# Splitting the sample rows earlier and holding back four gate units of an mLSTM layer

### What does this kernel compute?

```python
def mlstm_layer(x, C0, n0, m0, chunk, norm_g, w_in, gate_bias, out_g, w_out):
    z = rmsnorm(x, norm_g) @ w_in
    q, k, v, o, ig, fg = jnp.split(z, C_SPLITS, axis=-1)
    k = k * DH_C ** -0.5
    ...
    h, C, n, m = mlstm(q, k, v, ig + bias_i, fg + bias_f, C0, n0, m0, chunk)
    h = head_rmsnorm(h, out_g) * jax.nn.sigmoid(o)
    return h @ w_out, C, n, m

# the recurrence inside mlstm, per head and step
#   C = decay * C + outer(v * w_k, k);  n = decay * n + k * w_k
#   h = (q @ C) / max(|q . n|, exp(-m))
```

### What does the change do?

- The split sample rows (q3, k3, v3) and the product row for n get memory of their own, under two of the raw weight buffers; GpSimd zeroes it. ScalarE and VectorE split the rows within the last steps of the projection's transposes.
- Only gate units 26 to 29 still run between the transposes. The other four are held back: unit 30 before the first head's numerators, unit 31 behind them, units 32 and 33 behind the last head's sums. Their weights are already split. Their evacuations, their sigmoids and the gating are cut to match.
- In the last head the sample products go ahead of the numerators.
- As the rows lie under raw weight buffers, the output projection's first two weight pairs go to the other two buffers; its last two pairs are loaded after the last query broadcast, and the next FFN's weights after the last output unit is split.

```diff
...
+        with ExitStack() as st:
+            sbuf(st, "rows_below", [P, 8, 256])
+            q3 = sbuf(st, "q3", [64, D], F32R)
+            k3 = sbuf(st, "k3", [96, D], F32R)
+            v3 = sbuf(st, "v3", [96, D], F32R)
+            pn_row = sbuf(st, "pn_row", [NB, D])
...
-        q3 = actA[0][:, :, :].rearrange("p a b -> p (a b)")[0:64, 0:D]
-        k3 = actA[1][:, :, :].rearrange("p a b -> p (a b)")[0:96, 0:D]
-        v3 = actA[1][:, :, :].rearrange("p a b -> p (a b)")[0:96, D:2 * D]
         def seq_bank(b, n):
...
+            if U_OUT1 <= u < U_OUT1 + 8:
+                return u // 2 + (2 if u < U_OUT1 + 4 else -2)
+            return u // 2
+        def in1_bank(e):
...
                 c_load(b)
-            for n in range(4):
-                load_raw(U_OUT1 // 2 + n, w_out1[:, :, 256 * n:256 * n + 256])
+            for n in range(2):
+                load_raw(U_OUT1 // 2 + 2 + n, w_out1[:, :, 256 * n:256 * n + 256])
             for b in range(NB):
                 sp.wait_ge(sem("c_added"), 2 * b + 2)
                 sp.dma_start(C_sample[0, b].rearrange("h e d -> e h d"), cs[b % CRING][:]
@@ -424,6 +437,11 @@
                     sp.wait_ge(sem(f"c_stored{n % CRING}"), 16 * (n // CRING))
                     sp.wait_ge(sem("q_mult"), 2 * (n - CRING) + 2)
                     c_load(n)
+            sp.wait_ge(sem("q_b"), 2 * NB)
+            for n in range(2):
+                load_raw(U_OUT1 // 2 + n, w_out1[:, :, 512 + 256 * n:768 + 256 * n])
+            sp.wait_ge(sem("lo_ready"), U_OUT1 + 8)
             ffn_loads(1, U_UP1, U_DN1)
...
             G.memset(sel[:, H - 1:H], 1.0).then_inc(sem("pool_set"), 1)
+            pool.wait_ge(sem("lo_ready"), U_IN1 + 30)
+            for rows_of in (q3, k3, v3):
+                G.memset(rows_of[:].bitcast(F32), 0.0).then_inc(sem("pool_set"), 1)
...
             pool.wait_ge(sem("num_sample"), NB)
-            for t in range(2):
-                a = 24 + 4 * t
-                G.tensor_tensor(z1[:, a:a + 4, :], z1[:, a:a + 4, :], z1[:, a - 8:a - 4, :], ALU.mult).then_inc(sem("o1_gated"), 1)
+            for a, b in ((24, 28), (28, 30), (30, 31), (31, 32)):
+                if a >= 30:
+                    pool.wait_ge(sem("gate_act"), a - 27)
+                G.tensor_tensor(z1[:, a:b, :], z1[:, a:b, :], z1[:, a - 8:b - 8, :], ALU.mult).then_inc(sem("o1_gated"), 1)
             ffn_pool(1, 3)
...
                 if j >= 1:
-                    split_hi(U_IN1 + 30 + j)
+                    if j < 4:
+                        split_hi(U_IN1 + 30 + j)
                     job_out(2 * j - 2)
                     job_out(2 * j - 1)
+                if j == 2:
+                    act.wait_ge(sem("pool_set"), 10)
+                    act.wait_ge(sem("jobs_out"), len(JOBS) + 2)
+                    A(q3[0:NB, :], ts1["q"][:], ACT.Copy).then_inc(sem("rows_hi"), 1)
+                if j == 4:
+                    act.wait_ge(sem("jobs_out"), len(JOBS) + 4)
+                    A(k3[0:NB, :], ts1["k"][:], ACT.Copy).then_inc(sem("rows_hi"), 1)
+                if j == 5:
+                    A(k3[64:64 + NB, :], ts1["k"][:], ACT.Copy).then_inc(sem("rows_hi"), 1)
+                if j >= 6:
+                    act.wait_ge(sem("v_weighted"), 1)
+                    A(v3[32 * (j - 6):32 * (j - 6) + NB, :], ts1["v"][:], ACT.Copy).then_inc(sem("rows_hi"), 1)
                 if j == 3:
...
-                        act.wait_ge(sem("mm_done"), U_OUT1)
-                        A(q3[0:NB, :], ts1["q"][:], ACT.Copy).then_inc(sem("rows_hi"), 1)
-                        A(k3[0:NB, :], ts1["k"][:], ACT.Copy).then_inc(sem("rows_hi"), 1)
-                        act.wait_ge(sem("v_weighted"), 1)
-                        A(v3[0:NB, :], ts1["v"][:], ACT.Copy).then_inc(sem("rows_hi"), 1)
-                        A(v3[32:32 + NB, :], ts1["v"][:], ACT.Copy).then_inc(sem("rows_hi"), 1)
-                        A(k3[64:64 + NB, :], ts1["k"][:], ACT.Copy).then_inc(sem("rows_hi"), 1)
                     v_mask(h)
+                    if h in (1, 2):
+                        split_hi(U_IN1 + 33 + h)
                     if h == 3:
-                        act.wait_ge(sem("evac1_done"), 36)
-                        A(z1[:, 24:32, :], z1[:, 24:32, :], ACT.Sigmoid).then_inc(sem("gate_act"), 1)
+                        act.wait_ge(sem("evac1_done"), 34)
+                        A(z1[:, 24:30, :], z1[:, 24:30, :], ACT.Sigmoid).then_inc(sem("gate_act"), 1)
                 if h >= 1:
...
             rsqrt_seed("h1", 1, R_I, R_T, R_B)
+            for c in (30, 31):
+                act.wait_ge(sem("evac1_done"), c + 5)
+                A(z1[:, c, :], z1[:, c, :], ACT.Sigmoid).then_inc(sem("gate_act"), 1)
...
             n_stored += 3
+            act.wait_ge(sem("mm_done"), U_OUT1)
             for h in range(H):
                 act.wait_ge(sem("mix1"), h + 1)
                 A(actA[0][:, h, :], z1[:, 8 + h, :], ACT.Copy).then_inc(sem("mix1_hi"), 1)
+            split_hi(U_OUT1 + 2)
+            split_hi(U_OUT1 + 3)
             act.wait_ge(sem("stored"), 16 * n_stored)
             for c in range(CRING):
...
             for j in range(8):
-                if j:
+                if 1 <= j < 5:
                     split_lo(U_IN1 + 29 + j)
-                in1(26 + j, 24 + j, 1.0)
+                if j < 4:
+                    in1(26 + j, 24 + j, 1.0)
                 if j == 0:
                     dve.wait_ge(sem("m_hi"), 2)
                     V.tensor_tensor(m3[32:32 + H, 0:TP], R_M[:, 0:TP], m3[0:H, 0:TP].bitcast(F32), ALU.subtract).then_inc(sem("m_lo"), 1)
+                if j == 3:
+                    rows_lo(1, "q", q3[32:32 + NB, :], q3[0:NB, :])
+                if j == 5:
+                    rows_lo(2, "k", k3[32:32 + NB, :], k3[0:NB, :])
                 if j == 4:
...
-            dve.wait_ge(sem("n_step"), 4)
-            V.tensor_reduce(s8[:, 12, :], prod[0:NB, :].rearrange("p (h d) -> p h d", h=H), AX, ALU.add).then_inc(sem("den_sample"), 1)
-            dve.wait_ge(sem("den_sample"), 1)
+            in1(30, 28, 1.0)
             for h in range(H):
                 if h + 1 < H:
                     head_exponent(h + 1)
+                if h == 0:
+                    in1(31, 29, 1.0)
+                if h in (2, 3):
+                    split_lo(U_IN1 + 32 + h)
+                if h == 4:
+                    dve.wait_ge(sem("n_step"), 4)
+                    V.tensor_reduce(s8[:, 12, :], pn_row[:].rearrange("p (h d) -> p h d", h=H), AX, ALU.add).then_inc(sem("den_sample"), 1)
                 c_update(h)
                 if h + 1 < H:
...
             V.scalar_tensor_tensor(R_I[:, TP:T], bank[4][0:H, 0:NB], 1.0 / DC, R_D[:, TP:T], ALU.mult, ALU.add).then_inc(sem("h1_var"), 1)
+            in1(32, 30, 1.0)
             newton("h1", 1, R_I, R_T, R_B)
             step(V.tensor_copy(m3[0:H, :], R_B))
             V.tensor_tensor(m3[32:32 + H, :], R_B, m3[0:H, :].bitcast(F32), ALU.subtract).then_inc(sem("h1_rstd"), 1)
+            in1(33, 31, 1.0)
...
             for j in range(8):
-                in1_unit(26 + j)
+                if j < 4:
+                    in1_unit(26 + j)
...
             pe.wait_ge(sem("m_lo"), 1)
+            def held_unit(e):
+                claim(in1_bank(e), "evac1_done", e + 3)
+                unit(U_IN1 + e, in1_bank(e), actA)
             head_m(0)
             head_s(0)
-            for h in range(H):
-                if h + 1 < H:
-                    head_m(h + 1)
-                head_num(h)
+            held_unit(30)
+            def sample_products(h):
                 if h == 0:
                     pe.wait_ge(sem("rows_lo"), 3)
                 c_outer(h)
                 q_bcast(h, 0)
+            for h in range(H):
                 if h + 1 < H:
+                    head_m(h + 1)
+                if h == H - 1:
+                    sample_products(h)
+                    q_bcast(h, 1)
+                head_num(h)
+                if h == 0:
+                    held_unit(31)
+                if h + 1 < H:
+                    sample_products(h)
                     head_s(h + 1)
-                q_bcast(h, 1)
+                    q_bcast(h, 1)
                 if h >= 2:
                     head_squares(h - 2)
...
             ins.then_inc(sem("head_ss"), 1)
+            held_unit(32)
+            held_unit(33)
...
```

More of the change, by code:

```diff
@@ L278, in first_col, with pair_of @@
             return H if u == U_IN1 + 1 else P * (u % 2)
+        def pair_of(u):
+            if U_OUT1 <= u < U_OUT1 + 8:
+                return u // 2 + (2 if u < U_OUT1 + 4 else -2)
+            return u // 2
+        def in1_bank(e):
+            return {30: 6, 31: 1, 32: 5, 33: 6}.get(e, (E_IN1 + e) % RING)
         def row_tiles(u):
@@ L566, in _ @@
             c_decay(1)
-            pn = prod[0:NB, :].rearrange("p (h d) -> p h d", h=H)
+            pn = pn_row[:].rearrange("p (h d) -> p h d", h=H)
```

(45 more changed lines are left out.)

### Where does the old version spend its time?

The page is one execution under the profiler, slowest core; times in us unless marked ns, Lnnn a source line. Parts: engine busy times, 40 slices in busy tenths (PEclk is TensorE's granted clock), DMA queues, the critical chain, the costliest instruction groups (busy, mean ns, idle before and its releaser), DMA issues.

```text
span 917.9 us, 16933 instructions
## 1 busy us (share of the span) xinstructions
PE 840.2 (92%) x6158; PEld 756.8 (82%) x6158; DVE 606.8 (66%) x924; ACT 424.0 (46%) x711; POOL 258.6 (28%) x225
## 2 busy tenths in 40 slices
PE   4899995987949999999999999969969999999997
PEld 2888883661539999999999999856639999999997
DVE  3678976552056988886567556564686888887453
ACT  3544323332135655555546333555335755555443
POOL 6155956721102322221010000351122322222010
PEclk9999996575769999999999999975779999999999
DMA  9947579753754555544657668203444555543541
GB/s 279 305 136 231 187 243 326 254 190 99 223 167 154 177 181 179 181 151 134 192 153 216 189 182 251 94 24 92 117 138 138 175 192 183 183 160 127 182 134 48
DMA packets 153925, 159.83 MB, mean 174 GB/s; under 512 B 10800, under 2 KB 135356, under 8 KB 153854
## 3 DMA queue, kind: packets, MB, share of 16 engines
q1 hardware_dynamic: 145568, 153.21, 52.3%
q10 hardware_dynamic: 7438, 4.21, 1.6%
q0 software_dynamic: 864, 1.68, 0.7%
HBM read 150.76 MB, written 8.50 MB: 174 GB/s over the span
## 4 chain that ended last, share of the span: by engine, by line
PE 77%; DVE 9%; ACT 4%; SPq 3%; DMA 3%; issue 3%; POOL 1%; ACTq 0%; DVEq 0%
PE bank L1525 21%; PE bank L1526 21%; PE bank L1527 20%; DVE w_lo L1027 2%; PE bank L1740 2%; DMA w_raw<-in_ab_w_in 2%; DVE sc_all L1082 1%; PE bank L1918 1%; PE bank L1871 1%; DMA kv<-in_cache_k 1%; SPq L319 1%; PE bank L1699 1%; SPq L339 1%; ACT w_hi L607 1%; PE bank L1893 1%
## 5 line engine op out<-in xcount | busy, mean ns | idle before, releaser
L1027 DVE TENSOR_TENSOR w_lo<-w_raw,w_hi 128x1024 fp32r<-128x1024 f32 (+2 forms) x230 | 296.6, 1292 | 91.8 <-ACT w_hi L607 91.6
L607 ACT ACTIVATE w_hi<-w_raw 128x1024 fp32r<-128x1024 f32 (+2 forms) x230 | 227.8, 992 | 260.5 <-PE bank L1527 253.2
L1525 PE MATMUL bank<-actB_hi,w_hi 128*128 128x264 f32 x704 | 200.1, 284 | 0.0
L1526 PE MATMUL bank<-actB_lo,w_hi 128*128 128x264 f32 x704 | 199.5, 283 | 0.0
L1527 PE MATMUL bank<-actB_hi,w_lo 128*128 128x264 f32 x704 | 199.3, 283 | 0.0
L1525 PE MATMUL bank<-actA_hi,w_hi 128*128 128x264 f32 x624 | 183.8, 294 | 9.1 <-DVE w_lo L1027 6.2
L1526 PE MATMUL bank<-actA_lo,w_hi 128*128 128x264 f32 x624 | 179.0, 287 | 0.0
L1527 PE MATMUL bank<-actA_hi,w_lo 128*128 128x264 f32 x624 | 178.8, 286 | 0.0
L1525 PEld LDWEIGHTS bank<-actA_hi,w_hi 128*128 128x128 f32 x624 | 119.9, 192 | 16.8 <-issue 13.0
L1526 PEld LDWEIGHTS bank<-actB_lo,w_hi 128*128 128x128 f32 x704 | 132.7, 188 | 0.1
L1525 PEld LDWEIGHTS bank<-actB_hi,w_hi 128*128 128x128 f32 x704 | 132.6, 188 | 0.1
(11 more groups left out here) (349 smaller groups left out, 1148.9 us busy)
## 6 DMA issues: line engine op xcount, KB each, us to landing
w_raw<-in_ffn_w SPq DMA_DIRECT2D x44, 1024.0 KB, 5.1
kv<-in_cache_k SPq DMA_DIRECT2D x64, 256.0 KB, 3.8
w_raw<-in_c_w_in SPq DMA_DIRECT2D x16, 1024.0 KB, 5.6
w_raw<-in_ab_w_in SPq DMA_DIRECT2D x14, 1024.0 KB, 7.0
w_raw<-in_ffn_w SPq DMA_DIRECT2D x16, 768.0 KB, 4.4
w_raw<-in_ffn_w SPq DMA_DIRECT2D x16, 640.0 KB, 4.1
w_raw<-in_cache_v SPq DMA_DIRECT2D x24, 256.0 KB, 5.0
v_far<-in_cache_v SPq DMA_DIRECT2D x16, 256.0 KB, 5.1
```

The lines of the kernel that those rows point to most:

```text
L607: A(whi[u % RING][:, 0:nk, :], raw[u // 2 % RING][:, 0:nk, first_col(u):first_col(u) + P], ACT.Copy).then_inc(sem("hi_ready"), 1)
L1027: V.tensor_tensor(wlo[u % RING][:, 0:nk, :], raw[u // 2 % RING][:, 0:nk, first_col(u):first_col(u) + P], whi[u % RING][:, 0:nk, :].bitcast ...
L1525: M(bank[b][:, 0:T], hi[:, k, :], src[0][:, k0 + k, :], start=first and k == 0, stop=False)
L1526: M(bank[b][:, 0:T], hi[:, k, :], src[1][:, k0 + k, :], start=False, stop=False)
```

### How long did it take before?

| | |
|---|---|
| median of 3 runs | 923.86 us (918.79 to 931.68) |
| profiled execution, its own time | 919.8 us |
| its span | 917.9 us |
| TensorE (PE) busy | 840.2 us (92% of the span) |
| VectorE (DVE) busy | 606.8 us (66%) |
| ScalarE (ACT) busy | 424.0 us (46%) |
| GpSimd (POOL) busy | 258.6 us (28%) |
| HBM traffic | 174 GB/s over the span |

### What was expected?

TensorE, partly at half clock, was taken to set the pace between the second layer's input and output projections. 6 + 17 + 1 - 3 = 21 us off 919.8 gave 900 us, 887 to 917 in 8 of 10 cases.

### Did it help?

New time over old: 0.967, so faster.

The kernel after takes 895.23 us (median of 4 runs, 893.93 to 897.79). Measured beside it, the kernel before takes 926.97 us (918.79 to 931.68): a ratio of 0.967, 95% interval 0.959 to 0.975. Beside the later experiments the kernel before had medians of 918.9 to 922.3 us, so the gain is nearer 24 to 27 us than 32. The profiled execution takes 895.82 us (before: 919.8 us), its span is 894.0 us (before: 917.9 us).

What follows compares the result with a forecast made beforehand.

Steps and rivals of the forecast that it cites:

- the heads set the pace and follow the clock: Second layer's heads: TensorE paces them, 11.0 us each at clock 0.50, 6.1 at 1.00; about four heads gain some 17 us.
- the clock fell as TensorE idled: Before the first outer product: idling at the transposes' ends and 5.27 us for sample rows dropped the clock for about five heads.
- the projection's end shrinks by 6 us: End of the second layer's input projection: about 28 to 22 us, the first outer product about 6 us earlier.
- the two units behind the last head fill a hole for free: Behind the last head: two gate units of 2.90 us each go into TensorE's 6.00 us wait for the norm.
- the end of the last head gains 1 us net: Last head: products ahead of numerators gain about 1 us, net of two later sigmoids with a 1.28 us table load.
- late FFN weights cost 3 us: FFN weights fetched after the last output unit is split: ScalarE waits about 5 us for them, 3 us return as delay.
- The early split of the rows: Beside the projection's transposes: splitting the sample rows there removes TensorE's 5.27 us wait before the first outer product.
- the sum of 21 us: Whole kernel: 6 + 17 + 1 - 3 = 21 us off the profiled 919.8 us, part hanging on the clock.

### Why was the prediction right, and where its steps were not?

The prediction was 900 us with a range of 887 to 917; measured are 895.2 us. **The main cause is TensorE's clock.** In the kernel before, the heads of the mLSTM ran for 42.5 us at half clock, though the profile shows TensorE busy all the while; after the change they run at full clock. Each head has one outer product for its sample's state. From the first to the seventh of them it takes 35.2 us after, 54.2 before: 19.1 of the 23.9 us by which the profiled spans differ. Three comparisons show that dense matmuls ahead of the heads decide it. With dense matmuls of constants added in that kernel's wait ahead of the first outer product, and nothing moved, it took 902.8 us, beside 922.3 without them; with more of them, so that they filled the wait whole, 902.4 us beside 920.9. With the two held units in the first head put back among the transposes, the kernel after took 915.4 us, at half clock for over 40 us, although the wait for the sample rows was gone. And with the last two units then moved from behind the last head into the first, it took 902.9 us, with the heads at full clock again. The new memory of the rows is not the cause: the eight matmuls of an outer product take 1.11 us at full clock in both kernels.

- **That the heads set the pace and follow the clock**, 11.0 us each at 0.50 and 6.1 us at 1.00: right. The gain was put at 17 us; it measured 19.1 us.
- **That the clock fell as TensorE idled, at the ends of the transposes and then for 5.27 us for the sample rows**: right for the fall that cost the time. The trace has two falls. One, near 603.4 us, came behind gaps of 1.30 and 0.99 us and was over after 3.4 us. The other, near 610.2 us, came inside the 5.27 us wait and lasted 44.4 us. But the wait is not needed for a long fall: with the wait gone and no unit in the first head, the clock fell behind a gap of 2.12 us and stayed low for 47.8 us. Nor does the fall alone cost the time: what cost it is that the heads' own matmuls did not end it for four heads.
- **That the projection's end shrinks by 6 us**: too small. From the first transposes to the first head it was 9.3 us less (27.6 to 18.2 us); two units put back there cost 4.2 us. The sum set the wait against the two units put in its place and had no term for the way from there to the first outer product. This way fell by another 2.2 us (12.0 to 9.9 us), although it took in two units of 2.9 us, for the wait of 5.27 us had gone and it no longer ran partly at half clock.
- **That the two units behind the last head fill a hole for free**: nearly. With none behind the last head the kernel took 902.9 us, 7.6 us more (5.3 us between the profiled executions, of which 4.2 us lie among the transposes). But from the last head's sums to the output projection it took 13.3 us with the two units and 11.3 us without.
- **That the end of the last head gains 1 us net**: wrong sign. From the seventh outer product to the output projection it is 1.5 us more. With the last sample's products placed first, TensorE waits 1.27 us for VectorE's state update. Its broadcast for the norm then waits 1.13 us for ScalarE, which comes to it late behind the two held sigmoids with their table load and three stores.
- **That late FFN weights cost 3 us**: right. The stage grew by 2.9 us; with the late loads alone put into the kernel before it grew by 2.3 us. For the rest, the clock at the output projection's start was low for 1.7 us longer than before.
- **The early split of the rows** was counted as part of one block. Put back into the first head, it cost 7.9 us (903.1 us): a wait of 2.25 us was left, the clock fell right behind it, and it was low for 10.2 us.

That the sum of 21 us came so near the profiled 23.9 us is in part luck. The projection's end and the heads gave 7.6 us more than their terms; the end of the last head gave 2.5 us less, and 2.3 us were lost at the kernel's start and end, which the sum left out.

Open stays how long a half clock lasts once the heads run in it. It lasted 6.8, 10.2, 37.6, 44.4 and 47.8 us in kernels with the same heads. Making the wait 3 us longer, with no matmul added, made the kernel before faster (907.5 us against 918.9), so the length depends on timing in a way that these runs don't explain. Open is also whether the added matmuls must be dense or need only close the gaps; no run closed them with small matmuls.

### What carries over to other kernels?

When small matmuls follow a thin stretch, look first at which clock they run at: the same heads took 9.8 to 11.0 us or 5.3 to 6.3 us, and the busy row was full in both. Moving dense work that must be done anyway to just before such a stretch, with no hole between, was worth more here than the wait that it filled. The other way, two dense units less at that place, cost 20 us, so a reorder that seems free on the path can lose more by the clock than it saves.

### What did the runs show of the hardware?

- The clock showed two levels here, 1.00 and 0.50 (2.4 and 1.2 GHz). A busy row did not mean recovery: heads with 10.00 of 10 us busy stayed at 0.50 for four heads, while the clock rose under the dense matmuls of the output projection within about 3 us before (689.2 to 692.1) and 4.6 us after (661.8 to 666.4). The Trainium skill ("TensorE: Matmul & The Clock Gate", What's actually happening) calls the throttled state the default, which activity releases. The traces agree on the two levels and, in the output projection, on the release by dense work; they add that a stretch which the profile calls busy may stay throttled, here for 42.5 us.
- The clock stood at 1.00 while TensorE idled: in the kernel before it rose near 606.8 us, just as TensorE ran out of work, and fell near 610.2 us with TensorE still idle. So the clock at which a stretch begins is read from the rows of its wait, not only from those of the work ahead of it.
- A longer wait made a kernel faster: 907.5 us with TensorE idle for 8.08 us, 918.9 us with 5.27 us, by a half clock that ended sooner.
